# A trunk step on one core: a direct portion of weights runs second within each pair of column tiles, and the convolution's columns come in another order

## The edit

In a pair the slots run p1, d0, p0, p3, p2, d1 where they ran p1, p0, d0, p2, p3, d1; the loads and ScalarE's copies follow. In the first three heads the six convolution tiles come as C, X of group 0, C, X of group 1, then B of both, where they came as C, X, B of each group. The convolution of group 1 then has its input one pair earlier: its product is kept in `em` (the row of the denominator's bound, now loaded later and no longer in use by then) and its sum in `cg`. The products for the sample states move from the early to the middle place of pair 4, the state updates from before step 4 to after step 6 of it, and the squares of both groups to the next head's first pair. A reciprocal of the denominator moves from its helper to behind the next block's read.

```diff
@@ -120,7 +120,7 @@
     DOWN_BANK = (2, 3, 1, 4, 0, 5, 6, 7)
 
     PAIRS = TILES_H // 2
-    HALF_K = ("p1", "p0", "d0", "p2", "p3", "d1", "p4", "p5", "d2", "p6", "d3")
+    HALF_K = ("p1", "d0", "p0", "p3", "p2", "d1", "p4", "p5", "d2", "p6", "d3")
     QUARTERS = tuple(f"t{c}{q}" for c in range(2) for q in range(4))
     RAW_OF_SLOT = dict(p1="a21", p0="a11", d0="d0", p2="a11", p3="a12", d1="d1", p4="a21", p5="a12", d2="d2",
                        p6="a22", d3="d3")
@@ -144,7 +144,7 @@
     RAW_AT = {}
     for h, p in PLAN:
         if seven(h, p):
-            order = (("a21", "p4"), ("a22", "p6"), ("a11", "p4"), ("d0", "d0"), ("a12", "p5"), ("d1", "d1"),
+            order = (("a21", "p4"), ("a22", "p6"), ("d0", "d0"), ("a11", "p4"), ("a12", "p5"), ("d1", "d1"),
                      ("d2", "d2"), ("d3", "d3"))
         else:
             order = tuple((s, s) for s in QUARTERS)
@@ -171,7 +171,10 @@
         if j < 6:
             return (h * DK + COL_Q, h * DK + COL_K, h * DV + COL_V, h * DV + COL_V + P,
                     h * DV + COL_O, h * DV + COL_O + P)[j]
-        g, c = (j - 6) // 3, (COL_C, COL_X, COL_B)[(j - 6) % 3]
+        if h == H - 1:
+            g, c = (j - 6) // 3, (COL_C, COL_X, COL_B)[(j - 6) % 3]
+        else:
+            g, c = ((0, COL_C), (0, COL_X), (1, COL_C), (1, COL_X), (0, COL_B), (1, COL_B))[j - 6]
         return h * (GH * P) + c + g * P
 
     with ExitStack() as ctx:
@@ -309,6 +312,7 @@
         xa = at("xa", [P, 4, HT], F32, R0 + 6 * TILE)
         xb = at("xb", [P, 4, HT], F32, R0 + 14 * TILE)
         quad = lambda x, s, t: x[:, 8 * s + t:8 * s + t + 7:2, :]
+        em_t = em.rearrange("p (a t) -> p a t", a=2)
         own_conv = lambda g: mixf[:, 2 * (NG - GH + g):2 * (NG - GH + g) + 2, :]
         own_out = lambda j: mixf[:, 2 * (KT - GH + j):2 * (KT - GH + j) + 2, :]
         reach, decay = qn, qa
@@ -724,13 +728,13 @@
                 pe.wait_ge(tile_read, i)
                 operand(1)
                 half_product(n, "p1", "c", True, False)
-                half_product(n + 1, "p0", "a", True, False, before)
-                direct_part(n + 2, 2, (("b", 0, True, False, None), ("c", 1, False, False, (copy_q, 3 * g + 1))))
+                direct_part(n + 1, 2, (("b", 0, True, False, None), ("c", 1, False, False, (copy_q, 3 * g + 1))))
+                half_product(n + 2, "p0", "a", True, False, before)
                 if early:
                     early()
+                half_product(n + 3, "p3", "b", False, False)
                 operand(2)
-                half_product(n + 3, "p2", "a", False, False, (copy_q, 3 * g + 2))
-                half_product(n + 4, "p3", "b", False, False)
+                half_product(n + 4, "p2", "a", False, False, (copy_q, 3 * g + 2))
                 direct_part(n + 5, 3, (("b", 0, False, True, None), ("c", 1, False, False, None)))
                 if mid:
                     mid()
@@ -936,7 +940,7 @@
                     state_products()
                 if seven(h, 3):
                     seven_pair(h, 3, mid=numerator)
-                    seven_pair(h, 4, early=sample_states)
+                    seven_pair(h, 4, mid=sample_states)
                     head_squares()
                     seven_pair(h, 5)
                     seven_pair(h + 1, 0)
@@ -1224,9 +1228,9 @@
                 if seven(h, p):
                     if s == 0:
                         copy_bank(h, p, p5s, 3, "p1", 1)
-                    elif s == 1:
+                    elif s == 2:
                         copy_bank(h, p, p1s, 0, "p0", 0)
-                    elif s == 3:
+                    elif s == 4:
                         copy_bank(h, p, u2s, 0, "p2", 0)
                 n = FIRST[h, p] + s + 4
                 if n >= N_IN:
@@ -1334,7 +1338,7 @@
                 hv = h + 1
 
                 def weights_of_decay():
-                    act.wait_ge(row_in, h * 48 + 48)
+                    act.wait_ge(row_in, h * 48 + 32)
                     act.wait_ge(sel_ok, hv)
                     for c in range(NC):
                         act.activation(wgt[:, c, :], reach[:, c * CH:(c + 1) * CH], ACT.Exp,
@@ -1361,8 +1365,9 @@
                     act.dma_start(s_C[0, :, ds(h, 1)].rearrange("b h k v -> k (b h) v"), cs[:]).then_inc(c_out, 16)
 
                 def squares_of_y(g):
-                    act.wait_ge(tile_read, i + (8 + 3 * g + 2))
-                    act.activation(cv[:], own_conv(g), ACT.Square).then_inc(ysq_ok, 1)
+                    act.wait_ge(tile_read, i + ((10 + g if h < H - 1 else 8 + 3 * g) + 2))
+                    to = cg if h < H - 1 and g == 1 else cv
+                    act.activation(to[:], own_conv(g), ACT.Square).then_inc(ysq_ok, 1)
                     if h < H - 1:
                         act.dma_start(mix_d[GH * h + g], own_conv(g).rearrange("p a t -> p (a t)")).then_inc(mix_st, 16)
 
@@ -1405,17 +1410,17 @@
                     step(h, 3, 6)
                     prompt_state_out()
                     steps(h, 3, 7, 8, 9, 10)
-                    steps(h, 4, 0, 1, 2)
+                    steps(h, 4, 0, 1, 2, 3, 4)
                     squares_of_h()
-                    steps(h, 4, 3, 4, 5, 6)
+                    steps(h, 4, 5, 6, 7, 8, 9)
                     sample_states_out()
-                    steps(h, 4, 7, 8)
-                    squares_of_y(0)
-                    steps(h, 4, 9, 10)
+                    step(h, 4, 10)
                     steps(h, 5, 0, 1, 2)
                     root_of_h()
                     steps(h, 5, 3, 4, 5, 6, 7, 8, 9, 10)
-                    steps(h + 1, 0, 0, 1, 2)
+                    steps(h + 1, 0, 0, 1)
+                    squares_of_y(0)
+                    step(h + 1, 0, 2)
                     squares_of_y(1)
                     steps(h + 1, 0, 3, 4, 5, 6, 7, 8, 9, 10)
                     return
@@ -1794,7 +1799,7 @@
 
             def spread(h):
 
-                for s, dst in ((0, reach), (1, decay), (2, em)):
+                for s, dst in ((0, reach), (1, decay)):
                     pool.dma_start(dst[:], rows_d[s, h:h + 1].to_broadcast([P, T])).then_inc(row_in, 16)
 
             pool.wait_ge(rows_ok, 2)
@@ -1808,6 +1813,9 @@
 
                 if h:
                     pool.wait_ge(xsp_st, 80 * h)
+                    pool.wait_ge(ysq_ok, 2 * h)
+                pool.wait_ge(row_in, 48 * h + 32)
+                pool.dma_start(em[:], rows_d[2, h:h + 1].to_broadcast([P, T])).then_inc(row_in, 16)
                 pool.wait_ge(w_exp, h + 1)
                 wp = wgt[:, 0:NC, :]
                 pool.affine_select(out=wp, in_=wp, compare_op=ALU.is_ge, fill=0.0, base=0,
@@ -2141,7 +2149,7 @@
                     u3(h, p)
 
                 def rows_of_head():
-                    dve.wait_ge(row_in, h * 48 + 48)
+                    dve.wait_ge(row_in, h * 48 + 32)
                     dve.wait_ge(tile_read, i + 2)
                     dve.wait_ge(const_ok, 3)
                     by_sample = lambda v: v.rearrange("p (b t) -> p b t", t=TS)
@@ -2176,7 +2184,8 @@
 
                 def sum_squares(g):
                     dve.wait_ge(ysq_ok, 2 * h + g + 1)
-                    link(tt(ssq_c[:], ssq_c[:], cv[:], ALU.add))
+                    squared = cg if h < H - 1 and g == 1 else cv
+                    link(tt(ssq_c[:], ssq_c[:], squared[:], ALU.add))
                     dve.sem_inc(ssc_ok, 1)
 
                 def conv_columns(g):
@@ -2191,13 +2200,16 @@
                     evac(tt(cg[:], pair(1 + j), rstd[:], ALU.mult))
                     gate_again(j)
 
-                def gate_again(j):
+                def gate_again(j, gate=cg):
                     dve.wait_ge(tile_read, i + (j + 2))
-                    link(tt(cg[:], cg[:], rstd[:], ALU.mult))
-
-                uf, cf = flat(cg), flat(cv)
-                us = uf[:, TP:T].rearrange("p (b t) -> p b t", t=TS)
-                cvs = cf[:, TP:T].rearrange("p (b t) -> p b t", t=TS)
+                    link(tt(gate[:], gate[:], rstd[:], ALU.mult))
+
+                def conv_views(g):
+
+                    u, c = (em_t, cg) if h < H - 1 and g == 1 else (cg, cv)
+                    by_sample = lambda v: v[:, TP:T].rearrange("p (b t) -> p b t", t=TS)
+                    return flat(u), flat(c), by_sample(flat(u)), by_sample(flat(c))
+
                 st = cstate.rearrange("p (b r) -> p b r", r=2)
 
                 def add_tap(dst, src, w):
@@ -2208,8 +2220,9 @@
                     evac(tt(cg[:], pair(1 + j), cg[:], ALU.mult))
                     dve.wait_ge(tile_read, i + (j + 2))
 
-                def conv_prompt(t0, t1):
-
+                def conv_prompt(g, t0, t1):
+
+                    uf, cf, _, _ = conv_views(g)
                     link(ts(cf[:, t0:t1], uf[:, t0:t1], taps[:, 2:3], None, ALU.mult))
                     n = min(t1, TP)
                     for w, back in ((1, 1), (0, 2)):
@@ -2218,6 +2231,7 @@
 
                 def conv_sample(g):
 
```

(66 more changed lines are left out.)

## The computation

```python
D_MODEL, SEQ, DEC_BATCH, DEC_SEQ = 2048, 512, 8, 8      # 512 prompt + 64 sample tokens
D_CONV, ML_HEADS, ML_DK, ML_DV = 1024, 4, 128, 256

xn = _rmsnorm(x, n1g)
z = xn @ w_in
bg, cg, xt, q, k, v, o, ig, fg = jnp.split(z, _SPLIT_IDX, axis=-1)
u = cg * xt
pad = jnp.concatenate([conv_buf.astype(u.dtype), u], axis=1)
conv = sum(pad[:, j:j + S] * conv_w[j] for j in range(CONV_W))
new_buf = pad[:, -(CONV_W - 1):].astype(jnp.float32)
y_conv = _rmsnorm(bg * conv, conv_g)
...
h, C1, n1, m1 = _mlstm_chunked(qh, kh, vh, li, lf, C0, n0, m0)
h = _rmsnorm(h.astype(x.dtype), ml_g.reshape(ML_HEADS, ML_DV)).reshape(Bsz, S, ML_HEADS * ML_DV)
y_ml = jax.nn.sigmoid(o) * h
x = x + jnp.concatenate([y_conv, y_ml], axis=-1) @ w_out
hn = _rmsnorm(x, n2g)
x = x + (jax.nn.silu(hn @ wg) * (hn @ wu)) @ wd
```

## Where the time went without the edit

| | |
|---|---|
| median of three runs | 2473.04 us (2472.39 to 2474.11) |
| the profiled execution | 2471.85 us, span 2470.1 us |
| TensorE matmul busy | 2425.1 us (98%) |
| TensorE weight load busy | 2357.2 us (95%) |
| VectorE busy | 1823.0 us (74%) |
| ScalarE busy | 1069.5 us (43%) |
| granted TensorE clock, mean | 0.995 |

### Profiler output for the unedited kernel

How to read it: one execution, slowest core, us unless ns; L and a number is a source line. 1 busy time by engine, 2 the same in 40 slices (tenths; PEclk the granted TensorE clock), 3 DMA queues, 4 the chain that set the end, 5 groups by cost and what they waited for, 6 DMA issues and landing times.

```text
span 2470.1 us, 43920 instructions
## 1 busy us (share of the span) xinstructions
PE 2425.1 (98%) x17328; PEld 2357.2 (95%) x17328; DVE 1823.0 (74%) x2600; ACT 1069.5 (43%) x1778; POOL 56.6 (2%) x86
## 2 busy tenths in 40 slices
PE   9999999989999999999999999999999999999998
PEld 8989999989999998999999999999999899999886
DVE  7777687686687678778777877787777866766535
ACT  5355656556233335443444443443343533634313
POOL 0010000000100000000000000000000000000100
PEclk9999999999999999999999999999999999999999
DMA  6533433343536565343434433434333655745822
GB/s 140 143 107 92 123 119 112 90 134 105 182 95 190 173 210 175 107 130 110 130 106 118 127 112 115 125 111 121 113 101 111 247 156 156 268 131 144 281 77 77
DMA packets 463913, 337.47 MB, mean 137 GB/s; under 512 B 16150, under 2 KB 431026, under 8 KB 461344
## 3 DMA queue, kind: packets, MB, share of 16 engines
q1 hardware_dynamic: 405240, 250.29, 34.6%
q10 hardware_dynamic: 52312, 60.19, 7.8%
q0 software_dynamic: 6160, 24.21, 2.7%
HBM read 272.74 MB, written 61.90 MB: 135 GB/s over the span
## 4 chain that ended last, share of the span: by engine, by line
PE 59%; DVE 1%; ACT 1%; issue 0%; DMA 0%; SPq 0%; DVEq 0%; ACTq 0%
PE ps L1000 17%; PE ps L1004 17%; PE ps L1002 17%; PE ps L1015 2%; PE ps L1118 2%; PE ps L1120 2%; PE ps L1122 2%; PE ps L1145 0%; DMA opraw<-hop 0%; PE ps L1126 0%; PE ps L1127 0%; DVE oplo L2673 0%; PE ps L1027 0%; DVE gw_ring L2660 0%; DVE dwlo L2929 0%
## 5 line engine op out<-in xcount | busy, mean ns | idle before, releaser
L1000 PE MATMUL ps<-ophi,gw_ring 128*128 128x288 f32 x3208 | 952.3, 297 | 5.3 <-DVE up L2717 3.8
L1002 PE MATMUL ps<-oplo,gw_ring 128*128 128x288 f32 x3208 | 949.0, 296 | 0.0
L1004 PE MATMUL ps<-ophi,gw_ring 128*128 128x288 f32 x3208 | 947.3, 295 | 0.0
L1000 PEld LDWEIGHTS ps<-ophi,gw_ring 128*128 128x128 f32 x3208 | 603.6, 188 | 6.5 <-DVE up L2717 4.3
L1004 PEld LDWEIGHTS ps<-ophi,gw_ring 128*128 128x128 f32 x3208 | 606.0, 189 | 0.0
L1002 PEld LDWEIGHTS ps<-oplo,gw_ring 128*128 128x128 f32 x3208 | 604.0, 188 | 0.1
L1540 ACT ACTIVATE gw_ring<-graw_a 128x1024 fp32r<-128x1024 f32 x191 | 202.2, 1059 | 268.7 <-PE ps L1004 253.3
L2660 DVE TENSOR_TENSOR gw_ring<-graw_a,gw_ring 128x1024 fp32r<-128x1024 f32 x191 | 233.8, 1224 | 110.7 <-ACT gw_ring L1540 110.1
L2660 DVE TENSOR_TENSOR gw_ring<-wsum,gw_ring 128x1024 fp32r<-128x1024 f32 x115 | 140.5, 1222 | 81.7 <-ACT gw_ring L1540 81.7
L1204 ACT ACTIVATE whi<-wraw 128x512 fp32r<-128x512 f32 x164 | 101.9, 628 | 184.8 <-PE ps L678 47.4
L711 PE MATMUL ps<-xhi,whi 128*128 128x288 f32 x576 | 171.6, 298 | 6.8 <-DVE wlo L1881 4.4
(11 more groups left out here) (432 smaller groups left out, 4286.0 us busy)
## 6 DMA issues: line engine op xcount, KB each, us to landing
wraw<-in_w_in_dram SPq DMA_DIRECT2D x122, 256.0 KB, 3.0
graw_a<-in_w_ffn_gate_dram SPq DMA_DIRECT2D x59, 512.0 KB, 3.7
graw_a<-in_w_ffn_up_dram SPq DMA_DIRECT2D x59, 512.0 KB, 4.8
graw_a<-in_w_ffn_down_dram SPq DMA_DIRECT2D x42, 512.0 KB, 5.9
wmore<-in_w_in_dram SPq DMA_DIRECT2D x70, 256.0 KB, 2.8
wraw<-in_w_out_dram SPq DMA_DIRECT2D x32, 512.0 KB, 3.9
opraw<-hop SPq DMA_DIRECT2D x14, 1152.0 KB, 11.0
graw_b<-in_w_ffn_gate_dram SPq DMA_DIRECT2D x29, 512.0 KB, 3.7
```

What stands on the lines that cost most here:

```text
L1000: pe.matmul(out, gw_ring[:, slot, 0, k, :], ophi[p][:, k, :], start=start and k == 0, stop=False, skip_group_check=True)
L1002: pe.matmul(out, gw_ring[:, slot, 0, k, :], oplo[p][:, k, :], start=False, stop=False, skip_group_check=True)
L1004: mm = pe.matmul(out, gw_ring[:, slot, 1, k, :], ophi[p][:, k, :], start=False, stop=k == GK - 1, skip_group_check=True)
```

## Measured

Change in run time: -1.1%.

| | before | after |
|---|---|---|
| median | 2472.72 us (2472.17 to 2474.11, 4 runs) | 2445.09 us (2444.05 to 2446.92, 4 runs) |
| ratio after to before | | 0.9888, 95% interval 0.9871 to 0.9905 |
| span of the profiled execution | 2470.1 us | 2443.3 us |
| TensorE matmul busy | 2425.1 us | 2416.8 us |
| mean granted TensorE clock | 0.995 | 0.998 |

What follows compares the result with a forecast made beforehand. TensorE was taken to set the time, busy 2425 of 2470 us. Of 25.2 us of input-projection waits, 11 were counted left or new, so 14 us gained: 2473 - 14 = 2459 us, range 2449 to 2470.

Steps and rivals of the forecast that it cites:

- The place of the largest wait: Input projection, next head's first pair: TensorE waits 4.1 us per head for VectorE's late bank-a read, 12.2 us in all.
- The 15.6 us of VectorE: Two pairs after the late read: VectorE busy 15.6 of 24 us, and TensorE does not wait there.
- 11 of the 25.2 us left or new: Input projection: 11 us of waits remain or return elsewhere as VectorE's total work stays, leaving 14 us gained.
- the crowded first half of the last pair: Early pair 5: convolution joins the root's reciprocals; in the slower case, it and bank c's deadline each stall TensorE 1.8 us.
- TensorE's 2425 us of busy time as fixed: Whole kernel: TensorE is busy 2425 of 2470 us, so only part of the waits ahead of matmuls can be regained.
- Putting the direct portion second takes the 3.0: Before bank a is needed: 24 more matmuls, 3.1 us at 0.13 us each, remove 3.0 us of waits.
- The price that the forecast named for it: Bank c: ScalarE's 0.41 us copy, behind both VectorE reads, falls due 1.6 us earlier.
- The other side: Some nine pairs: bank c's deadline and crowded pair 5 cost 32 us against 25 gained, 2480 us; slower by over 0.2%: 0.11.

## Afterwards

### Why the direction was right and the size wrong

The forecast was a gain of 14 us, 25.2 us of waits less 11 us left or new. Measured are 27.6 us. The main cause of the outcome is the order of VectorE's work: the new column order lets the second group's convolution run early in a head's last pair instead of right ahead of the read that frees a PSUM bank for the next head. With that column order and the moves that belong to it, and the old slot order, the kernel took 2445.83 us, as good as the whole change at 2445.09; with this convolution put back late in the changed kernel it took 2459.01 us.

- **The place of the largest wait: right.** TensorE set the time, and 12.2 of its 25.2 us of waits stood behind VectorE's late read at the end of each head. They are gone. VectorE's load in that pair hardly fell (23.2 us of 24 after, 23.1 of 25 before); its order did. (The 15.6 us of VectorE that the forecast gives for two pairs on are 15.7 in the row; nothing hangs on it.)
- **"11 of the 25.2 us left or new": this term was too large.** Measured are 7.0 us: 2.3 us that stayed and 4.7 us new. The forecast feared that the crowded first half of the last pair would stall TensorE; it does not, since nothing there is read late enough to hold a bank beyond 0.8 us per head. The term was guessed from the load of VectorE, and no row showed it. This is 4.0 us of the shortfall.
- **The step that failed most: a wait was priced at its own length.** The forecast took TensorE's 2425 us of busy time as fixed, so that only waits could be given back. It fell by 8.3 us, to 2416.8, with the same 17328 matmuls. Of that, 4.9 us stood behind the three waits of about 4 us: there TensorE ran at 0.50 of its clock, a matmul every 0.24 us instead of every 0.13. The forecast put this at nothing. The page's mean clock of 0.995 and the 0.96 in the stretch that the forecast quoted both showed it, and it was not read. With 28 idle transposes put into each of these waits in the kernel before, the bank came free nearly as late as before (212.69 against 213.01 us), the clock stayed at 1.00, and the kernel took 2465.89 us where the one before took 2471.76; 4.3 us of that lie in the pairs. The Trainium skill, "TensorE: Matmul & The Clock Gate", section "What's actually happening", says that the clock of the array is set by how busy it has lately been; this case's trace agrees (0.50 behind 4.05 us of standing still). The Trainium skill, same page, section "Terms", puts the penalty at about the time spent throttled times one less the ratio. The 4.9 us are worked out from the rows in that way, and the 4.3 us that the filled waits gave back are near it.
- **The restart and the other stages: not in the sum.** About 1.7 us more went in the pairs; restarts behind the nine waits that are gone make some 0.9 of it, an estimate, and the rest is open. Some 2 us of the span lie outside the pairs; there the half clock behind a wait in the FFN that both kernels have cost 1.3 us less in the profiled execution. That part is no effect of the change.
- **"Putting the direct portion second takes the 3.0": wrong as a gain.** The slot order alone made the pairs 5.9 us longer (2475.09 us against 2471.76). The price that the forecast named for it, that ScalarE's copy of bank c falls due earlier, is real there: 15.3 us of waits on that copy. It comes behind both reads of VectorE, so a late VectorE is waited for a few matmuls later. In the whole change it costs nothing, because VectorE is no longer late.
- **What the forecast did not see:** in the new slot order (p3 ahead of p2) 12 matmuls instead of 24 stand between the product that opens bank a and the one that needs ScalarE's copy of it. In pair 4 of each head that is too few, because ScalarE has itself waited 4.01 us for VectorE, which is busy with two reciprocals of 1.95 us and the head's outputs; that is the new wait of 1.58 us per head. With the old slots 0.5 us per head is waited for each of the reads at the ends of the last two pairs and 0.7 us for late weights instead, so the two orders come out even (7.0 and 6.5 us of waits).
- **The other side** (2480 us from 1.8 us more in some nine pairs) did not come: the crowded pair holds TensorE up for 0.8 us per head. With the convolution put back late, TensorE does wait 3.7 us per head for the copy of bank c, so that path is real where VectorE is late.

The late convolution accounts for about half of the gain. With it the kernel is still 12.8 us faster than before (2459.01 against 2471.76), with 15.9 us of waits in the pairs instead of 25.2: the smaller waits went with the new column order and the moves that belong to it.

Not tried by themselves were the moved state updates and the moved reciprocal; the 4.4 us of waits on late weights went with them and the rest of the new schedule, and how they share them is open.

### What to carry to other kernels

Look at what the bottleneck's feeder does right ahead of the read that frees a buffer, not at how busy the feeder is: moving 4 us of work away from that read, with the load unchanged, gave half of this gain. A deadline moved later was worth nothing here, because another result behind the same late engine was due soon after; trace the next reader too. And price a wait of TensorE with the clock behind it: here a wait of 4.05 us cost 5.7.

### What was not expected of the hardware

The clock fell behind shorter waits as well: with the slot order alone, waits of 2.58 to 2.75 us were followed by half clock (0.74 over 358 to 362 us, 0.82 over 214 to 218 us), while one of 2.22 us in that kernel and the 1.58 us waits of the changed kernel left it at 1.00. How much is lost behind one and the same wait differs: behind the FFN's 3.5 us wait it was 3.0 us of work in one kernel and 1.7 us in another, with nothing changed there. It differs within one execution too: with the convolution put back late, the waits of 3.71 to 3.72 us in the three heads were followed by a mean granted clock of 0.57 (209 to 217 us), 0.79 (379 to 387 us) and 0.79 (546 to 554 us), so about 1.3 us of the 13.9 us that this kernel is slower than the changed one is such chance in the profiled execution.
